# Expert blocks of 32 rows on four column quarters of TensorE instead of 64 rows on two halves

## The chip, the cores and the metric

The kernel runs on one core of a Trainium2 chip. A core has TensorE (matmuls, from SBUF into PSUM), VectorE, ScalarE and GpSimd (POOL in the profile), SyncE (SP), whose queue issues most loads and stores, and 16 DMA engines that all queues share. Each engine runs its own instruction stream in order, and the streams meet through semaphores. The metric is the device time of one execution in microseconds, the median of the runs.

## What is computed

One step of a decoder layer: projection, sparse attention beside a state-space scan, output projection, and then a mixture of 32 experts, of which every token takes two. 2048 prompt tokens and 32 sample tokens make 2080 rows and 4160 assignments. The part that the change touches, cut:

```python
def grouped_experts(xf, expert, gate, w_gate, w_up, w_down):
    # rows sorted by expert, each expert's rows padded to whole blocks
    def run(args):
        xb, e = args
        hdn = jax.nn.silu(xb @ w_gate[e]) * (xb @ w_up[e])   # 1024 -> 512, twice
        return hdn @ w_down[e]                               # 512 -> 1024
    yr = lax.map(run, (xr, blk_e)).reshape(cap, D)
    contrib = (yr.astype(jnp.float32) * row_w[:, None]).astype(xf.dtype)
    return jnp.zeros_like(xf).at[row_tok].add(contrib)
```

All of it is in float32. The block size is the kernel's own choice; the result doesn't depend on it.

## The kernel before

The stages run one after another; the change touches the last third. `mix_out` projects, normalises and routes, 128 tokens at a time. At its end VectorE counts each expert's rows, rounds them up to blocks of `BR` = 64 (`cnti`, `nb`, L2821 to L2826), gives each assignment a slot, and builds two one-hot tables, `onerow` (row within the block, L2850) and `oneblk` (block, L2853). TensorE multiplies them (L2917) into the list `rows`: which token stands in which row of which block. `blocks` holds the first block of each expert.

`experts` runs over the blocks in order, expert by expert (`over_blocks`, L2947). The engines work on neighbouring blocks at once:

- GpSimd waits until the row buffer `xg` has been read (`xt_ok`), copies the block's token numbers into `cur` (L2988) and issues two indirect DMAs (L2991), each of which fetches 32 rows of 1024 numbers as quarters of 256, one quarter per partition.
- VectorE turns `xg` in squares of 32x32 into `xT` (`turn_rows`, L3035), so that the 1024 inputs lie along the partitions. There is one `xg` and one `xT`.
- TensorE multiplies (`gate_up`, L3068): 8 steps over the inputs, and in each the two column halves, each with 64 rows as its stationary operand and 512 weight columns (256 of gate, 256 of up) as the moving one. The halves write to partitions 0 to 63 and 64 to 127 of `pgu`.
- ScalarE takes SiLU of the gate part (L2999), VectorE multiplies by the up part into `hid` (L3039), TensorE turns `hid` in two transposes (L3076), ScalarE copies the result to `hT` (L3003).
- TensorE multiplies by the down weights (`down`, L3084): 4 steps with two halves of 512 columns. VectorE copies `py` to `y` (L3045) once the stores of the block before have landed (`y_st`), and ScalarE's queue stores it in two transfers of 64 rows by 512 numbers (L3009). There is one `y`.

The order in each stream is written out. TensorE: gate/up of block b, down of block b-1, turn of the hidden rows of block b. VectorE: product of b, turn of the rows of b+1, result copy of b-1. ScalarE: SiLU of b, stores of b-1, copy of the turned hidden rows of b.

Weights are double buffered by expert (`wgu`, `wd`, even and odd). SP issues gate and up of expert e when the last gate/up of expert e-2 is done (`gu_ok`, L2967), then down when its last down product is done (`y_ok`, L2970). They come as 2 MB transfers in rows of 2 KB (gate, up) and 4 KB (down). After the last expert SP fills the unused blocks of `yslot` with zeros (L2977). `combine` then gathers each token's two result rows by slot, weighs and adds them, and applies the last norm.

Of the kernel before, what the change touches and what calls it, by code (L numbers as in the profile page):

```python
# [38 lines left out]
EPS = 1e-6  # L39
NEG = -1.0e30  # L40
LOW = -1.0e37
BR = 64
MAXBLK = 98
SHIFT = BR.bit_length() - 1
GROUP = 4
GW = GROUP * P
# [138 lines left out]
def bc(ap, shape):  # L185
    return ap.to_broadcast(list(shape))
# [2366 lines left out]
def mix_out(nc, io, keep):  # L2553
# [5 lines left out]
    with Alloc(nc, "mo") as a:  # L2559
# [30 lines left out]
        big = a.sb("big", [P, NT * 2, NEXP])  # L2590
# [5 lines left out]
        oneblk = a.sb("oneblk", [P, NT * 2, MAXBLK])  # L2596
# [121 lines left out]
        def _(v):  # L2718
# [115 lines left out]
            v.tensor_tensor(big[:], o12[:].rearrange("p t k e -> p (t k) e"), bc(base[:].unsqueeze(1), [P, 2 * NT, NEXP]), ALU.mult)  # L2834
            v.drain()
            v.tensor_reduce(slotf[:], big[:], AX.X, ALU.add)
# [11 lines left out]
            for c in range(2):  # L2848
                sl = slice(q * c, q * c + q)
                v.tensor_tensor(onerow[:, sl, :], bc(rowio[:].unsqueeze(1), [P, q, BR]), bc(lowf[:, sl].unsqueeze(2), [P, q, BR]), ALU.is_equal)  # L2850
                for i in range(q * c, q * c + q):
                    r = slice(0, rows_of(i // 2))
                    v.tensor_scalar(oneblk[r, i, :], blkio[r, :], blkf[r, i:i + 1], keep["tok"][r, i // 2:i // 2 + 1], ALU.is_equal, ALU.mult).then_inc(sm["oh_ok"], 1)  # L2853
            v.memset(keep["rows"][:, :, MAXBLK:MAXBLK + 1], 0)
            v.wait_ge(sm["map_ok"], 1)
            for q in range(4):
                for hh in range(2):
                    v.tensor_scalar(keep["rows"][32 * q:32 * q + 32, hh, 0:MAXBLK], pl[32 * hh:32 * hh + 32, 0:MAXBLK], 4.0, float(q), ALU.mult, ALU.add)
            v.drain()

        @block.tensor
        def _(pe):
# [51 lines left out]
            for i in range(2 * NT):  # L2914
                r = slice(0, rows_of(i // 2))
                pe.wait_ge(sm["oh_ok"], i + 1)
                mm = pe.matmul(pl[0:BR, 0:MAXBLK], onerow[r, i, :], oneblk[r, i, :], start=(i == 0), stop=(i == 2 * NT - 1))  # L2917
            mm.then_inc(sm["map_ok"], 1)


# [1 line left out]
def experts(nc, io, keep):  # L2922
# [5 lines left out]
    with Alloc(nc, "ex") as a:  # L2928
        wgu = [keep["ew_gu"], a.sb("wgu", [P, KD, 2, DE])]
        wd = [keep["ew_d"], a.sb("wd", [P, DE // P, D])]  # L2930
        rows = keep["rows"]
        cur = a.sb("cur", [P, 2], I32)
        xg = a.sb("xg", [P, 2, D // 4])
        xT = a.sb("xT", [P, KD, 2, 32])
        sg = a.sb("sg", [P, DE // 2])
        hid = a.sb("hid", [P, DE // 2])
        hT = a.sb("hT", [P, 2, 2, BR])
        y = a.sb("y", [P, D // 2])
        zero = a.sb("zero", [BR, D])
        pgu, ph, py = a.ps("pgu"), a.ps("ph"), a.ps("py")  # L2940
        names = ("xg_in", "xt_ok", "gu_ok", "sg_ok", "hid_ok", "h_t", "h_ok", "y_ok", "y_cp", "y_st", "zero_ok", "tail_st", "go")
# [20 lines left out]
        @block.sync  # L2962
        def _(sp):
            for e in range(1, NEXP):
                if e >= 2:
                    lo = sp.value_load(keep["blocks"][0:1, e - 1:e], min_val=1, max_val=MAXBLK)
                    sp.wait_ge(sm["gu_ok"], lo * 2)  # L2967
                load_gate_up(sp, io, wgu[e % 2], e, gu_in[e % 2])
                if e >= 2:
                    sp.wait_ge(sm["y_ok"], lo * 2)  # L2970
                load_down(sp, io, wd[e % 2], e, d_in[e % 2])

            n = sp.value_load(keep["blocks"][0:1, NEXP:NEXP + 1], min_val=1, max_val=MAXBLK)
            sp.wait_ge(sm["zero_ok"], 1)
            with sp.Fori(n, MAXBLK) as b:
                row = sp.snap(b * BR)
                sp.dma_start(io["yslot"][ds(row, BR), :], zero[:]).then_inc(sm["tail_st"], 16)  # L2977
            with sp.Fori(0, n):
                sp.sem_inc(sm["tail_st"], 16)
            sp.wait_ge(sm["tail_st"], 16 * MAXBLK)  # L2980

        @block.gpsimd
        def _(pool):
            pool.memset(zero[:], 0.0).then_inc(sm["zero_ok"], 1)
            n = pool.value_load(keep["blocks"][0:1, NEXP:NEXP + 1], min_val=1, max_val=MAXBLK)
            with pool.Fori(0, n + 1) as b:
                pool.wait_ge(sm["xt_ok"], b + 1)
                pool.tensor_copy(cur[:], rows[:, :, ds(b, 1)].squeeze(2))  # L2988
                pool.drain()
                for hh in range(2):  # L2990
                    pool.indirect_dma_start(xg[:, hh, :], None, quarters, bass.IndirectOffsetOnAxis(ap=cur[:, hh:hh + 1], axis=0)).then_inc(sm["xg_in"], 16)  # L2991

        @block.scalar
        def _(s):
            s.sem_inc(sm["y_st"], 32)

            def gate(b):
                s.wait_ge(sm["gu_ok"], 2 * b + 2)
                s.activation(sg[:], pgu[:, 0:DE // 2], ACT.Silu).then_inc(sm["sg_ok"], 1)  # L2999

            def turned_hidden(b):
                s.wait_ge(sm["h_t"], b + 1)
                s.activation(hT[:], ph[:, 0:2 * P].rearrange("p (k h t) -> p k h t", k=2, h=2), ACT.Copy).then_inc(sm["h_ok"], 1)  # L3003

            def store(b):
                row = s.snap(b * BR)
                s.wait_ge(sm["y_cp"], b + 2)
                for half in range(2):
                    s.dma_start(io["yslot"][ds(row, BR), 512 * half:512 * half + 512], y[BR * half:BR * half + BR, :]).then_inc(sm["y_st"], 16)  # L3009
# [227 lines left out]
def trunk_step(nc, io, stages=99):  # L3237
# [5 lines left out]
    with Alloc(nc, "keep") as a:  # L3243
# [86 lines left out]
```

## Time and profile before

| | before |
|---|---|
| runs, median of 3 (lowest to highest) | 3384.89 us (3375.96 to 3387.46) |
| span of the profiled execution | 3436.0 us |
| TensorE matmul, busy | 2812.0 us, 82% |
| TensorE weight load, busy | 1374.2 us, 40% |
| VectorE, busy | 1616.5 us, 47% |
| ScalarE, busy | 1040.2 us, 30% |
| GpSimd, busy | 810.3 us, 24% |
| moved by DMA | 456.08 MB, 133 GB/s over the span |

The profiled execution took 51 us longer than the median of the runs. Shares of the span are averages over stages with different limits; what a change in one stage does is read from that stage. Times in the rows below are microseconds from the span's start. A matmul in float32 stands in the trace as two records. "128*64 128x512" is a stationary operand of 128 rows and 64 columns with a moving one of 512 columns. Each record is listed with its whole passage through the array, so records overlap, and the pace is read from their starts.

### The profile page before, as it was taken

To read this page: it belongs to the slowest core of one execution; us is meant where nothing else is said; L and a number is where in the kernel's file an instruction comes from. 1 tells how busy PE (TensorE), PEld (TensorE's weight loads), DVE (VectorE), ACT (ScalarE), POOL (GpSimd) and SP (SyncE) were. 2 spreads that over 40 slices of the span, in tenths; PEclk is the share of its full clock that TensorE was granted. 3 is DMA by queue.
4 is the path that set the end of the run, shared out by engine and by line. 5 is a ranking of instruction groups with operands and counts; after the bars stand their busy time and mean duration, and the time that the engine had idled before them with its cause. 6 is when DMAs were issued, how large, how long until landed. Compare 5 with 4: busy or idle time off the path is not lost. (4 is left out here: it accounts for less than half of the span.)

```text
span 3436.0 us, 43104 instructions
## 1 busy us (share of the span) xinstructions
PE 2812.0 (82%) x14178; PEld 1374.2 (40%) x14179; DVE 1616.5 (47%) x3740; ACT 1040.2 (30%) x1887; POOL 810.3 (24%) x940
## 2 busy tenths in 40 slices
PE   7999997987945667787775668997899999999970
PEld 3545453354532334554554444443233333333320
DVE  1146467785856578888663333445111111111116
ACT  1123363562324568874453220010000000000002
POOL 1404040123540323223233320000211111111126
PEclk9999998987867767898998789998999999999985
DMA  5010101012340201100002644642788678886758
GB/s 203 29 47 30 54 24 50 10 36 72 104 129 30 61 29 33 35 29 13 13 10 91 218 147 145 213 153 69 260 289 301 230 251 280 304 293 244 266 181 332
DMA packets 239488, 456.08 MB, mean 133 GB/s; under 512 B 39212, under 2 KB 92958, under 8 KB 239342
## 3 DMA queue, kind: packets, MB, share of 16 engines
q1 hardware_dynamic: 195838, 334.50, 28.4%
q0 software_dynamic: 27872, 89.48, 8.3%
q10 hardware_dynamic: 15632, 30.29, 2.3%
q8 instruction: 75, 1.23, 0.2%
q14 instruction: 71, 0.58, 0.1%
HBM read 368.53 MB, written 85.65 MB: 132 GB/s over the span
## 5 line engine op out<-in xcount | busy, mean ns | idle before, releaser
L779 PE MATMUL pj_cm<-pj_xT,pj_w 128*64 128x512 f32 (+1 forms) x1216 | 394.8, 599 | 5.7 <-ACT pj_xst L677 3.2
L3039 DVE TENSOR_TENSOR ex_hid<-ex_sg,ex_pgu 128x256 f32<-128x256 f32 x83 | 35.0, 421 | 585.7 <-ACT ex_sg L2999 585.7
L3068 PE MATMUL ex_pgu<-pre_down_wgu,ex_xT 128*64 128x512 f32 x1312 | 292.1, 598 | 13.2 <-DVE ex_xT L3035 13.2
L3068 PE MATMUL ex_pgu<-ex_wgu,ex_xT 128*64 128x512 f32 x1344 | 297.7, 595 | 0.7 <-issue 0.7
L2221 PE MATMUL ap_SB<-keep_kT,ap_qs 64*128 64x512 f32 (+3 forms) x640 | 173.0, 634 | 105.1 <-DVE ap_m L2153 76.4
L779 PEld LDWEIGHTS pj_cm<-pj_xT,pj_w 128*64 128x64 f32 (+1 forms) x1216 | 153.2, 163 | 239.7 <-issue 229.8
L2232 PE MATMUL ap_TB<-keep_const,ap_L 128*128 128x128 f32 x1088 | 174.7, 303 | 68.9 <-ACT ap_PT L2014 48.4
L2002 ACT ACTIVATE ap_L<-ap_L,ap_nm 128x128 f32<-128x128 f32 (+15 forms) x128 | 153.2, 1197 | 194.6 <-DVE ap_nm L2158 183.7
L2232 PEld LDWEIGHTS ap_TB<-keep_const,ap_L 128*128 128x128 f32 x1088 | 128.1, 152 | 149.9 <-ACT ap_L L2002 59.2
L2991 POOL DMA_INDIRECT ex_xg<-xn,ex_cur x168 | 161.1, 959 | 104.2 <-issue 104.2
L703 ACT ACTIVATE se_U<-se_sc,se_cand 128x512 bf16<-128x512 f32 (+4 forms) x141 | 162.1, 1151 | 59.4 <-DVEq L525 59.3
L2014 ACT ACTIVATE ap_PT<-ap_TB 128x512 f32<-128x512 f32 (+3 forms) x320 | 155.3, 528 | 74.6 <-PE ap_TB L2232 73.4
L2241 PE MATMUL ap_OB<-ap_PT,keep_V 128*64 128x128 f32 x2176 | 158.2, 308 | 20.5 <-ACT ap_PT L2014 20.5
L504 DVE TENSOR_SCALAR_CACHE_REDUCE se_U<-se_sc,se_cand 128x384 bf16<-128x384 f32 (+7 forms) x162 | 165.0, 1050 | 12.6
L2241 PEld LDWEIGHTS ap_OB<-ap_PT,keep_V 128*64 128x64 f32 x2176 | 140.8, 157 | 61.3 <-ACT ap_PT L2014 40.7
L3003 ACT ACTIVATE ex_hT<-ex_ph 128x256 f32<-128x256 f32 x83 | 31.8, 383 | 440.7 <-issue 439.7
L3068 PEld LDWEIGHTS ex_pgu<-pre_down_wgu,ex_xT 128*64 128x64 f32 x1312 | 91.2, 137 | 185.0 <-issue 171.3
L3068 PEld LDWEIGHTS ex_pgu<-ex_wgu,ex_xT 128*64 128x64 f32 x1344 | 93.1, 137 | 175.4 <-issue 175.4
L2988 POOL COPY ex_cur<-pre_rows 128x2 int32 x84 | 15.4, 183 | 616.9 <-DVE ex_xT L3035 616.8
L3084 PE MATMUL ex_py<-ex_wd,ex_hT 128*64 128x512 f32 x672 | 153.1, 598 | 2.3 <-ACT ex_hT L3003 2.3
L2999 ACT ACTIVATE ex_sg<-ex_pgu 128x256 f32<-128x256 f32 x83 | 31.8, 383 | 403.0 <-PE ex_pgu L3068 403.0
L3084 PE MATMUL ex_py<-pre_down_wd,ex_hT 128*64 128x512 f32 x656 | 147.7, 592 | 0.0
(552 smaller groups left out, 4652.6 us busy)
## 6 DMA issues: line engine op xcount, KB each, us to landing
pre_down_wgu<-in_w_gate SPq DMA_DIRECT2D x16, 2048.0 KB
pre_down_wgu<-in_w_up SPq DMA_DIRECT2D x16, 2048.0 KB
pre_down_wd<-in_w_down SPq DMA_DIRECT2D x16, 2048.0 KB, 9.7
ex_wgu<-in_w_gate SPq DMA_DIRECT2D x16, 2048.0 KB
ex_wgu<-in_w_up SPq DMA_DIRECT2D x16, 2048.0 KB
ex_wd<-in_w_down SPq DMA_DIRECT2D x16, 2048.0 KB, 9.6
yslot<-ex_y ACTq DMA_DIRECT2D x166, 128.0 KB, 6.5
pj_x<-in_x_prompt SPq DMA_DIRECT2D x16, 512.0 KB, 5.3
```

The lines of the kernel that those rows point to most:

```text
L504: v.tensor_scalar(hits[s][:, 0:keys(h, s)], row_of(h, s), cand[:, s:s + 1].bitcast(F32), None, op, ALU.add, accum_out=cnt[:, s:s + 1])
L703: act_e.activation(hits[s][:, 0:keys(h, s)], row_of(h, s), ACT.Sign, bias=cand[:, s:s + 1].bitcast(F32), scale=-1.0, accum_out=cnt[:, s:s ...
L779: mm = pe.matmul(cm[u % 2][cols * n:cols * n + cols, 0:width_], w[:, k, c0:c0 + cols], xT[:, k, 0:width_], start=(k == 0), stop=(k == KD - 1))
L2002: s_.activation(L[:, u % 2, e, 0:n], L[:, u % 2, e, 0:n], ACT.Exp, bias=nm[:, h:h + 1], accum_out=rs[:, i % 2, h:h + 1]).then_inc(exp_ok, 1)
L2014: s_.activation(PT[:, e, o:o + w], TB[t % 2][:, 0:w], ACT.Copy).then_inc(pt_ok, 1)
L2221: pe.matmul(SB[:, 2 * (use % 2) + e, 0:w], qs[hs, i % 2, c, :], keep["kT"][hs, o:o + w], start=True, stop=True).then_inc(s_ok, 1)
L2232: mm = pe.transpose(TB[t % 2][:, j:j + P], L[:, u % 2, e, o + j:o + j + P], ident)
L2241: mm = pe.matmul(OB[HD * e:HD * e + HD, P * c:P * c + P], keep["V"][:, kb, HD * e:HD * e + HD], PT[:, e, P * kb:P * kb + P], start=(kb == ...
L2991: pool.indirect_dma_start(xg[:, hh, :], None, quarters, bass.IndirectOffsetOnAxis(ap=cur[:, hh:hh + 1], axis=0)).then_inc(sm["xg_in"], 16)
L3039: v.tensor_tensor(hid[:], sg[:], pgu[:, DE // 2:DE], ALU.mult).then_inc(sm["hid_ok"], 1)
L3068: mm = pe.matmul(pgu[BR * t:BR * t + BR, :], xT[:, k, :, :], wgu[par][:, k, :, 256 * t:256 * t + 256], start=(k == 0), stop=(k == KD - 1))
L3084: mm = pe.matmul(py[BR * t:BR * t + BR, :], hT[:, k % 2, k // 2, :], wd[par][:, k, 512 * t:512 * t + 512], start=(k == 0), stop=(k == 3))
```

## The change

A block has 32 rows (`BR` = 32), and there is room for 161 blocks instead of 98. One indirect DMA fetches the block, one row quarter in each of the 128 partitions, and one 32x32-square turn makes `xT`. Gate/up and down are split over four column quarters instead of two halves: each product has 32 rows as the stationary operand and 256 moving columns, and writes 32 partitions of PSUM. SiLU, the product and the copy of the turned hidden rows work on 128x128 instead of 128x256, one transpose replaces two, the result copy takes 256 columns, and the stores of a block are four transfers of 32 rows by 256 numbers. The semaphores count a product once instead of once per half, and stores by 64 instead of 32. In the routing the one-hot tables get 32 and 161 columns, `oneblk` shares memory with `big`, and the list `rows` loses its half index. The order of the streams, the buffers and the weight loads stay.

```diff
-BR = 64
-MAXBLK = 98
+BR = 32
+MAXBLK = 161
...
-                    v.tensor_scalar(oneblk[r, i, :], blkio[r, :], blkf[r, i:i + 1], keep["tok"][r, i // 2:i // 2 + 1], ALU.is_equal, ALU.mult).then_inc(sm["oh_ok"], 1)
+                    v.tensor_scalar(oneblk(r, i), blkio[r, :], blkf[r, i:i + 1], keep["tok"][r, i // 2:i // 2 + 1], ALU.is_equal, ALU.mult).then_inc(sm["oh_ok"], 1)
...
             for q in range(4):
-                for hh in range(2):
-                    v.tensor_scalar(keep["rows"][32 * q:32 * q + 32, hh, 0:MAXBLK], pl[32 * hh:32 * hh + 32, 0:MAXBLK], 4.0, float(q), ALU.mult, ALU.add)
+                v.tensor_scalar(keep["rows"][32 * q:32 * q + 32, 0:MAXBLK], pl[0:BR, 0:MAXBLK], 4.0, float(q), ALU.mult, ALU.add)
...
-        cur = a.sb("cur", [P, 2], I32)
-        xg = a.sb("xg", [P, 2, D // 4])
-        xT = a.sb("xT", [P, KD, 2, 32])
-        sg = a.sb("sg", [P, DE // 2])
-        hid = a.sb("hid", [P, DE // 2])
-        hT = a.sb("hT", [P, 2, 2, BR])
-        y = a.sb("y", [P, D // 2])
+        cur = a.sb("cur", [P, 1], I32)
+        xg = a.sb("xg", [P, D // 4])
+        xT = a.sb("xT", [P, KD, BR])
+        sg = a.sb("sg", [P, P])
+        hid = a.sb("hid", [P, P])
+        hT = a.sb("hT", [P, 4, BR])
+        y = a.sb("y", [P, D // 4])
...
-                    sp.wait_ge(sm["gu_ok"], lo * 2)
+                    sp.wait_ge(sm["gu_ok"], lo)
                 load_gate_up(sp, io, wgu[e % 2], e, gu_in[e % 2])
                 if e >= 2:
-                    sp.wait_ge(sm["y_ok"], lo * 2)
+                    sp.wait_ge(sm["y_ok"], lo)
...
-                pool.tensor_copy(cur[:], rows[:, :, ds(b, 1)].squeeze(2))
+                pool.tensor_copy(cur[:], rows[:, ds(b, 1)])
                 pool.drain()
-                for hh in range(2):
-                    pool.indirect_dma_start(xg[:, hh, :], None, quarters, bass.IndirectOffsetOnAxis(ap=cur[:, hh:hh + 1], axis=0)).then_inc(sm["xg_in"], 16)
+                pool.indirect_dma_start(xg[:], None, quarters, bass.IndirectOffsetOnAxis(ap=cur[:, 0:1], axis=0)).then_inc(sm["xg_in"], 16)
...
-                s.activation(sg[:], pgu[:, 0:DE // 2], ACT.Silu).then_inc(sm["sg_ok"], 1)
+                s.activation(sg[:], pgu[:, 0:P], ACT.Silu).then_inc(sm["sg_ok"], 1)
...
-                for half in range(2):
-                    s.dma_start(io["yslot"][ds(row, BR), 512 * half:512 * half + 512], y[BR * half:BR * half + BR, :]).then_inc(sm["y_st"], 16)
+                for q in range(4):
+                    s.dma_start(io["yslot"][ds(row, BR), 256 * q:256 * q + 256], y[BR * q:BR * q + BR, :]).then_inc(sm["y_st"], 16)
...
-                v.wait_ge(sm["y_st"], 32 * b + 32)
-                v.tensor_copy(y[:], py[:]).then_inc(sm["y_cp"], 1)
+                v.wait_ge(sm["y_st"], 64 * b + 64)
+                v.tensor_copy(y[:], py[:, 0:D // 4]).then_inc(sm["y_cp"], 1)
...
-                    for t in range(2):
-                        mm = pe.matmul(pgu[BR * t:BR * t + BR, :], xT[:, k, :, :],
-                                       wgu[par][:, k, :, 256 * t:256 * t + 256], start=(k == 0), stop=(k == KD - 1))
-                        if k == KD - 1:
-                            mm.then_inc(sm["gu_ok"], 1)
+                    for t in range(4):
+                        mm = pe.matmul(pgu[BR * t:BR * t + BR, 0:2 * P], xT[:, k, :],
+                                       wgu[par][:, k, :, P * t:P * t + P], start=(k == 0), stop=(k == KD - 1))
+                mm.then_inc(sm["gu_ok"], 1)
...
-                for k in range(2):
-                    mm = pe.transpose(ph[:, k * P:(k + 1) * P], hid[:, k * P:(k + 1) * P], ident)
-                mm.then_inc(sm["h_t"], 1)
+                pe.transpose(ph[:, 0:P], hid[:], ident).then_inc(sm["h_t"], 1)
...
                 for k in range(4):
-                    for t in range(2):
-                        mm = pe.matmul(py[BR * t:BR * t + BR, :], hT[:, k % 2, k // 2, :],
-                                       wd[par][:, k, 512 * t:512 * t + 512], start=(k == 0), stop=(k == 3))
-                        if k == 3:
-                            mm.then_inc(sm["y_ok"], 1)
+                    for t in range(4):
+                        mm = pe.matmul(py[BR * t:BR * t + BR, 0:D // 4], hT[:, k, :],
+                                       wd[par][:, k, 256 * t:256 * t + 256], start=(k == 0), stop=(k == 3))
+                mm.then_inc(sm["y_ok"], 1)
```

## Rows read from the trace of the kernel before

**Rows 1.** Stage window: us; PE, PEld, DVE, ACT, POOL busy; clock; DMA share; GB/s.

```profile
2432.00:3316.00 884.00, 883.24 (x4082) 291.51 (x4084) 141.15 (x244) 62.23 (x163) 172.17 (x246) 1.00 0.77 266
```

**Rows 2.** Table of waits, 2432 to 3316: who <- whom, total us, times, longest.

```profile
POOL ex_cur L2988 <- DVE ex_xT L3035: 611.3, 82, 8.3
...
DVE ex_y L3045 <- PE ex_py L3084: 165.2, 81, 2.1
...
DVE ex_xT L3035 <- DMA ex_xg<-xn,ex_cur: 1.7, 3, 0.7
```

**Rows 3.** Timeline from 2709 to 2725: start, us, engine, line [idle before <-releaser].

```profile
2709.51 3.60 PE L3084 MATMUL ex_py<-pre_down_wd,ex_hT 128*64 128x512 f32 x16
...
2709.75 0.38 ACT L2999 ACTIVATE ex_sg<-ex_pgu 128x256 f32<-128x256 f32 x1 [4.86 <-PE ex_pgu L3068]
...
2710.17 0.42 DVE L3039 TENSOR_TENSOR ex_hid<-ex_sg,ex_pgu 128x256 f32<-128x256 f32 x1 [7.01 <-ACT ex_sg L2999]
2710.51 0.70 DVE L3035 STREAM_TRANSPOSE ex_xT<-ex_xg 128x512 f32<-128x512 f32 x1
2711.37 0.18 POOL L2988 COPY ex_cur<-pre_rows 128x2 int32 x1 [7.48 <-DVE ex_xT L3035]
2712.49 0.97 POOL L2991 DMA_INDIRECT ex_xg<-xn,ex_cur  x1 [0.94 <-issue]
2713.04 0.44 PE L3076 MATMUL ex_ph<-keep_const,ex_hid 128*128 128x128 f32 x2
2713.28 0.69 DVE L3045 COPY ex_y<-ex_py 128x512 f32<-128x512 f32 x1 [2.07 <-PE ex_py L3084]
2713.41 7.09 PE L3068 MATMUL ex_pgu<-ex_wgu,ex_xT 128*64 128x512 f32 x32
...
2714.15 1.13 ACTq L3009 DMA_DIRECT2D yslot<-ex_y  x2
...
2720.33 3.60 PE L3084 MATMUL ex_py<-pre_down_wd,ex_hT 128*64 128x512 f32 x16
...
2724.00 0.37 SPq L195 DMA_DIRECT2D pre_down_wd<-in_w_down  x1
```

**Rows 4.** Timeline of TensorE in the sample attention: products on 32-column quarters.

```profile
1911.08 1.95 PE L2542 MATMUL as_OB<-as_V,as_PT 128*32 128x128 f32 x64
```

**Rows 5.** Groups by line and shape: xcount | busy us, mean ns | idle before.

```profile
L2014 ACT ACTIVATE ap_PT<-ap_TB 128x128 f32<-128x128 f32 x32 | 8.4, 278 | 1.5 <-PE ap_TB L2232 1.5
...
L2793 DVE STREAM_TRANSPOSE mo_xnT<-mo_xq 128x256 f32<-128x256 f32 x1 | 0.4, 446 | 0.1
...
L3045 DVE COPY ex_y<-ex_py 128x512 f32<-128x512 f32 x83 | 57.4, 691 | 174.6 <-PE ex_py L3084 174.6
...
L2853 DVE TENSOR_SCALAR mo_oneblk<-mo_blkio,mo_blkf,keep_const 128x98 f32<-128x98 f32 x32 | 7.9, 323 | 0.0
```

**Rows 6.** DMA queues (packets, MB, share): 2712.4:2717.0, 2717.0:2718.7, 2735.1:2737.3; gathers are q0.

```profile
q1 hardware_dynamic: 809, 1.65, 100.6%
...
q0 software_dynamic: 68, 0.21, 32.0%
...
q0 software_dynamic: 60, 0.18, 36.8%
```

**Rows 7.** Stores of L3009, landing: issued 2703 to 2705, then 2714 to 2716.

```profile
DMA to landing us min/median/max: 2.6/2.7/2.9
...
DMA to landing us min/median/max: 6.2/6.9/7.6
```

**Rows 8.** Window 2711 to 2724, and the down loads of the DMA issues.

```profile
2711.00:2724.00 13.00, 13.00 (x61) 4.13 (x58) 1.94 (x4) 0.77 (x2) 2.97 (x5) 1.00 0.99 360
...
pre_down_wd<-in_w_down SPq DMA_DIRECT2D x16, 2048.0 KB, 9.7
```

**Rows 9.** Timeline at the stage's end, and the window behind that wait.

```profile
3322.42 5.35 PE L3084 MATMUL ex_py<-ex_wd,ex_hT 128*64 128x512 f32 x16 [2.29 <-ACT ex_hT L3003]
...
3322.50:3325.90 3.40, 3.40 (x10) 0.96 (x12) 0.00 (x0) 0.00 (x0) 0.00 (x0) 0.50 0.18 42
```

More of the change, by code:

```diff
@@ L2589, in mix_out @@
         cnti = a.sb("cnti", [P, NEXP], I32)
-        big = a.sb("big", [P, NT * 2, NEXP])
+        OWN = 27
+        spare = a.sb("spare", [P, (2 * NT - OWN) * MAXBLK])
+        big = spare[:, 0:2 * NT * NEXP].rearrange("p (i e) -> p i e", e=NEXP)
         slotf = a.sb("slotf", [P, NT * 2])
@@ L2595, in mix_out, with oneblk @@
         blki, blkf = a.sb("blki", [P, NT * 2], I32), a.sb("blkf", [P, NT * 2])
-        oneblk = a.sb("oneblk", [P, NT * 2, MAXBLK])
+        ownblk = a.sb("ownblk", [P, OWN, MAXBLK])
+        def oneblk(r, i):
+            return ownblk[r, i, :] if i < OWN else spare[r, (i - OWN) * MAXBLK:(i - OWN + 1) * MAXBLK]
         tp = a.ps("tp")
@@ L2833, in _ @@
             v.drain()
-            v.tensor_tensor(big[:], o12[:].rearrange("p t k e -> p (t k) e"), bc(base[:].unsqueeze(1), [P, 2 * NT, NEXP]), ALU.mult)
+            v.tensor_tensor(big, o12[:].rearrange("p t k e -> p (t k) e"), bc(base[:].unsqueeze(1), [P, 2 * NT, NEXP]), ALU.mult)
             v.drain()
-            v.tensor_reduce(slotf[:], big[:], AX.X, ALU.add)
+            v.tensor_reduce(slotf[:], big, AX.X, ALU.add)
             v.drain()
@@ L2852, in _ @@
                     r = slice(0, rows_of(i // 2))
-                    v.tensor_scalar(oneblk[r, i, :], blkio[r, :], blkf[r, i:i + 1], keep["tok"][r, i // 2:i // 2 + 1], ALU.is_equal, ALU.mult).then_inc(sm["oh_ok"], 1)
-            v.memset(keep["rows"][:, :, MAXBLK:MAXBLK + 1], 0)
+                    v.tensor_scalar(oneblk(r, i), blkio[r, :], blkf[r, i:i + 1], keep["tok"][r, i // 2:i // 2 + 1], ALU.is_equal, ALU.mult).then_inc(sm["oh_ok"], 1)
+            v.memset(keep["rows"][:, MAXBLK:MAXBLK + 1], 0)
             v.wait_ge(sm["map_ok"], 1)
             for q in range(4):
-                for hh in range(2):
-                    v.tensor_scalar(keep["rows"][32 * q:32 * q + 32, hh, 0:MAXBLK], pl[32 * hh:32 * hh + 32, 0:MAXBLK], 4.0, float(q), ALU.mult, ALU.add)
+                v.tensor_scalar(keep["rows"][32 * q:32 * q + 32, 0:MAXBLK], pl[0:BR, 0:MAXBLK], 4.0, float(q), ALU.mult, ALU.add)
             v.drain()
@@ L2916, in _ @@
                 pe.wait_ge(sm["oh_ok"], i + 1)
-                mm = pe.matmul(pl[0:BR, 0:MAXBLK], onerow[r, i, :], oneblk[r, i, :], start=(i == 0), stop=(i == 2 * NT - 1))
+                mm = pe.matmul(pl[0:BR, 0:MAXBLK], onerow[r, i, :], oneblk(r, i), start=(i == 0), stop=(i == 2 * NT - 1))
             mm.then_inc(sm["map_ok"], 1)
@@ L2987, in _ @@
                 pool.wait_ge(sm["xt_ok"], b + 1)
-                pool.tensor_copy(cur[:], rows[:, :, ds(b, 1)].squeeze(2))
+                pool.tensor_copy(cur[:], rows[:, ds(b, 1)])
                 pool.drain()
-                for hh in range(2):
-                    pool.indirect_dma_start(xg[:, hh, :], None, quarters, bass.IndirectOffsetOnAxis(ap=cur[:, hh:hh + 1], axis=0)).then_inc(sm["xg_in"], 16)
+                pool.indirect_dma_start(xg[:], None, quarters, bass.IndirectOffsetOnAxis(ap=cur[:, 0:1], axis=0)).then_inc(sm["xg_in"], 16)
         @block.scalar
         def _(s):
-            s.sem_inc(sm["y_st"], 32)
+            s.sem_inc(sm["y_st"], 64)
             def gate(b):
-                s.wait_ge(sm["gu_ok"], 2 * b + 2)
-                s.activation(sg[:], pgu[:, 0:DE // 2], ACT.Silu).then_inc(sm["sg_ok"], 1)
+                s.wait_ge(sm["gu_ok"], b + 1)
+                s.activation(sg[:], pgu[:, 0:P], ACT.Silu).then_inc(sm["sg_ok"], 1)
             def turned_hidden(b):
                 s.wait_ge(sm["h_t"], b + 1)
-                s.activation(hT[:], ph[:, 0:2 * P].rearrange("p (k h t) -> p k h t", k=2, h=2), ACT.Copy).then_inc(sm["h_ok"], 1)
+                s.activation(hT[:], ph[:, 0:P].rearrange("p (k t) -> p k t", k=4), ACT.Copy).then_inc(sm["h_ok"], 1)
             def store(b):
@@ L3024, in _ @@
             store(n - 1)
-            s.wait_ge(sm["y_st"], n * 32 + 32)
+            s.wait_ge(sm["y_st"], n * 64 + 64)
             s.sem_inc(sm["go"], 1)
@@ L3033, in turn_rows @@
             def turn_rows(b):
-                v.wait_ge(sm["xg_in"], 32 * b + 32)
-                v.transpose(xT[:].rearrange("p k h t -> p h k t"), xg[:].rearrange("p h (k t) -> p h k t", t=32)).then_inc(sm["xt_ok"], 1)
+                v.wait_ge(sm["xg_in"], 16 * b + 16)
+                v.transpose(xT[:], xg[:].rearrange("p (k t) -> p k t", t=32)).then_inc(sm["xt_ok"], 1)
             def hidden(b):
                 v.wait_ge(sm["sg_ok"], b + 1)
-                v.tensor_tensor(hid[:], sg[:], pgu[:, DE // 2:DE], ALU.mult).then_inc(sm["hid_ok"], 1)
+                v.tensor_tensor(hid[:], sg[:], pgu[:, P:2 * P], ALU.mult).then_inc(sm["hid_ok"], 1)
                 turn_rows(b + 1)
             def rows_done(b):
-                v.wait_ge(sm["y_ok"], 2 * b + 2)
-                v.wait_ge(sm["y_st"], 32 * b + 32)
-                v.tensor_copy(y[:], py[:]).then_inc(sm["y_cp"], 1)
+                v.wait_ge(sm["y_ok"], b + 1)
+                v.wait_ge(sm["y_st"], 64 * b + 64)
+                v.tensor_copy(y[:], py[:, 0:D // 4]).then_inc(sm["y_cp"], 1)
             def first(b, par, j, begins):
@@ L3294, in trunk_step @@
         with Alloc(nc, "pre") as b:
-            keep["rows"] = b.sb("rows", [P, 2, MAXBLK + 1], I32)
+            keep["rows"] = b.sb("rows", [P, MAXBLK + 1], I32)
             keep["wo"], keep["wo_in"] = b.sb("wo", [P, KD, D]), b.sem("wo_in")
```

## The prediction

> **What bounds the kernel now.** I read the stage's windows first. In the expert stage TensorE is busy for 883.24 of 884 us at the full clock [rows 1], so it sets the pace there. The table of waits for the same stretch agrees: POOL waits 611.3 us for the turned rows and the result copy 165.2 for down, all of it TensorE's beat, while the turn of the rows waits for its gather 1.7 us in all, in 3 places [rows 2]. Then the timeline of one block gives the beat [rows 3]: gate/up starts at 2713.41, the down product of the block before at 2720.33 (first at 2709.51), the turn of the hidden rows at 2713.04. From down to down that is 10.82 us: 6.9 of gate/up (sixteen matmul pairs), 3.5 of down, 0.4 of turn and its gaps. The copy of the result ran 83 times, once a block [rows 5], so the stage is 83 x 10.82 = 898 us.
>
> The other thing to see in that timeline are two rings that go round once a block, since `xg` and `y` have one buffer each. The gather ring: turned rows (ends 2711.21) - POOL copy (2711.37) - indirect DMA (2712.49, then a second) - landing - next turn. The store ring: result copied (ends 2713.97) - stores issued on ScalarE's queue (2714.15) - landing - next copy. Both take less than 10.82 us now, so nobody sees them.
>
> **How many blocks.** The routing of the reference's own inputs, counted, gives 83 blocks of 64 rows, as the trace has, and 147 of 32 rows, 4.6 an expert instead of 2.6.
>
> **TensorE's part.** Gate/up becomes 32 products of 256 columns instead of 16 of 512, down 16 instead of 8, the turn one instead of two. Whether four column quarters really run at once is shown elsewhere in this trace: 64 matmul records of 128 columns on 32-column quarters take 1.95 us [rows 4], or 0.122 us for each four. Today's two halves of 512 columns take 0.43 us per pair (6.9/16); 256 columns in four quarters should take half, 0.215, and twice the row of 128 columns is 0.244, the upper end. Two records to a product: 16 fours for gate/up and 8 for down, 3.44 + 1.72, and 0.3 for the turn: 5.5 us a block (5.9 + 0.3 at the upper end: 6.2). TensorE alone: 147 x 5.5 = 809 us, 89 us less than now.
>
> **The small steps.** SiLU and the copy of the turned hidden rows go to 128x128: 278 ns by the row for that shape [rows 5], from 0.38; the turn of the rows to 128x256: 0.45 instead of 0.70 [rows 3, 5]; the copy of the result to 256 columns, about the 0.42 that a 256-wide VectorE step takes now [rows 3]. SiLU and the product with it (0.24 after gate/up as at 2709.51 to 2709.75, then 0.28 and 0.3) still end inside the 1.72 us of down: nothing, with 0.9 us of cover. The hidden rows are tighter: after down, the wait to the result copy (2713.28 less the end of down's issue, 2709.51 + 3.43), that copy, four stores and the ScalarE copy come to 0.34 + 0.42 + 0.18 + 2.4 + 0.3 = 3.7 us, and TensorE needs them after turn and gate/up, 0.3 + 3.44 = 3.74. Nothing is left over; a slip of 0.2 us on every block would be 30 us, and stays in the range. The routing's 34 one-hot rows get 161 columns instead of 98 at 323 ns each now [rows 5]; half as much again would be 5 us, fewer row copies and a narrower `onerow` give some back: taken as nothing. The zero rows on SP's queue follow the last weight load and are fewer bytes: nothing. The first block needs one indirect DMA less (0.97), the stage's last block two store issues more (1.1): nothing.
>
> **The gather ring, per block.** 0.16 to POOL's copy, 1.12 to the indirect DMA, 0.97 for its issue [rows 3], landing, 0.1 to wake, 0.45 to turn. The landing is what differs. With no weights on the way, 60 packets of two gathers have gone 2.2 us after the first issue ended (2735.10) [rows 6]; a lone gather in 2.2 makes the ring 5.0 us, under 5.5. With a weight load in flight the gather issued at 2712.49 (ended 2713.46) has no packet until 2717.0, only weights do; 68 packets follow by 2718.7 [rows 6]. So a lone gather lands between 3.5 and 5.2 us after its issue; I take 4.9, near the end where the packets were seen. The ring under load: 2.8 + 4.9 = 7.7 us (6.3 to 8.0).
>
> **The store ring, per block.** One block now stores 32 rows in four transfers of 32 KB instead of 64 rows in two of 128 KB, and ScalarE issues them one after another: two take 1.13 us [rows 3], so the fourth starts 1.9 after the first. Copy 0.42, hand-over 0.18, 1.9, landing, 0.1 to wake. A late landing holds VectorE at the result copy, and behind it in VectorE's order stand the next product with SiLU and the next turn of rows, for which TensorE waits. Landing without load is 2.6 to 2.9 us, under load 6.2 to 7.6 [rows 7]. Ring without load: 5.2 to 5.5, just at TensorE's beat. Under load the smaller transfer has less data but the same queue ahead: its floor is the unloaded 2.6 plus the 2.7 us by which a lone gather lands later under load (4.9 against 2.2), 5.3; its ceiling is 7.6. I take 5.7, nearer the floor because the data part shrinks four times. Ring under load: 2.6 + 5.7 = 8.3 us (7.9 to 10.2).
>
> Here a rule of the Trainium skill speaks against the change: "DMA: Bandwidth & Descriptors", section "Rules for kernel authors", says to coalesce many small transfers, since under 64 KB one pays mostly overhead; 128 KB become 32 KB here. The same page, section "Anatomy of one DMA", puts a transfer at a fixed 2.0 us plus bytes at 436 GB/s, an estimate of 2.1 us for 32 KB; the unloaded rows come near it, the loaded ones do not. By that figure the sum would be TensorE's 809 us alone (first rival).
>
> **How long the load lasts.** Each expert brings three transfers of 2 MB. Gate and up go out when gate/up of the expert's last block is done, here ahead of the down at 2709.51 [rows 3]; the DMA engines were 0.99 busy for 2711 to 2724 at 360 GB/s in all [rows 8]; down was held back by the down product until 2724.00 [rows 3] and landed in 9.7 us, the median of its kind [rows 8]. After the change that product comes sooner, within 9 us, and the third load lines up behind the first two. 6.29 MB at 360 GB/s is 17.5 us; the two stretches added, less 2 us of start, are 20. I take 18.3 of an expert's 4.6 x 5.5 = 25 us. So 18.3/8 = 2.3 blocks of each expert run at the rings' pace and the rest at TensorE's. The rings run beside each other; the first block of a load issued its transfers before the load was under way, so I take 7.8 us as the mean slow block, between the two rings and nearer the gather's.
>
> **Sum.** 31 loads x 2.3 blocks x (7.8 - 5.5) = 164 us on top of 809: 973 against 898, +75 us. The profiled span is 3436.0, so 3511 there; it lies 51 us over the median of the runs, which I leave as it is: 3384.9 + 75 = 3460 us. Ends: rings at 7.0 and 2.5 blocks give 116, +27; rings at 9.0 and 2.2 blocks give 239, +150.
>
> **The rivals.**
> 1. *Faster: TensorE sets the pace.* If the small transfers land under load about as they do without it, both rings stay at or under 5.5 and the stage is 809: 3296 us. It decides where 31 x 2.3 x (P - 5.5) = 89, at a ring of P = 6.75 us, that is a gather landing within 3.9 us and a fourth store within 4.1 under load. For it: the gather's floor of 3.5. Against it: no packet of the gather before 3.5 us, and 6.2 us as the quickest of the loaded stores read here. 0.07 for the whole gain; 0.13 for rings between 5.9 and 7.0, -62 to +27 us. The first of these is what the page's figure above would give.
> 2. *Slower still: stores land as late as today, and the waits cost the clock.* With a landing of 7.6 the store ring is 10.2, 2.0 blocks are slow, 31 x 2.0 x 4.7 = 291, +200. And after a wait of 2.29 us near the stage's end the granted clock was 0.50, the 1.2 of 1.2 and 2.4 GHz, and the same down product took 5.35 instead of 3.60 us [rows 9]. The rings would open such waits ahead of down in each load; one spell a load is 1.75 x 31 = 54 us, where TensorE is not waiting anyway. Against: a fourth of the data per transfer. +150 to +250 us: 0.12.
> 3. *The quarters do not overlap by four.* At two at a time a block of 32 rows costs 10.6 us: 147 x 10.6 - 898 = +660, 4045 us. The 64 records speak against it [rows 4]. 0.01.
>
> **How the numbers follow.** The forecast, +27 to +150 around +75, has 0.67. A measurement of this kernel can tell about 0.3%, 10 us. Faster: 0.07 and somewhat over half of the 0.13 between, 0.15. Same: 0.03. Slower: 0.67 + 0.12 + 0.01 and the rest of the between, 0.82. The range that leaves out no more than 0.2 drops rival 1, the between cases below -25, half of rival 2 and rival 3: 3360 to 3570. The forecast's own range is 3412 to 3535.
>
> **What would show it.** In the trace after: gate/up on 32-column quarters, a record about every 54 ns, and the turn once a block, or the TensorE part is wrong. Block starts 5.5 us apart in the last blocks of an expert and 7 to 8.5 in the first ones, with the weight load inside those; the result copy waiting for a store or the turn of the rows for a gather, each over 100 us in the table of waits where the one was never seen and the other had 1.7. Fourth stores landing in 5 to 6.5 us, gathers in 4.5 to 5.2. If no block is longer than 6 us, the rings are wrong and rival 1 holds; if all blocks are, the unloaded ring or the 3.7 us against 3.74 was mis-sized; a granted clock under 1.00 in the stage is rival 2.

## The result and the profile after

| | before | after |
|---|---|---|
| runs, median (lowest to highest) | 3385.23 us (3375.96 to 3387.46) | 3445.99 us (3443.34 to 3447.57) |
| ratio, 95% interval | | 1.0183 (1.0168 to 1.0199) |
| span of the profiled execution | 3436.0 us | 3445.8 us |
| from the first instruction of the expert stage to the first of `combine` | 921.7 us | 984.4 us |

The change costs 61 us. The two profiled stages differ by 62.7, so the whole difference lies in the expert stage. The two spans differ by 10 only because the profiled execution of before took 52 us longer ahead of that stage, in code that the change leaves alone: its experts began at 2412.0 us, those of after at 2359.7, and in the profile of e6 below, with the code of before up to there, at 2354.9. That is the 51 us by which the first span lay over its median.

The stage's window, answering [rows 1]; the columns are us, then PE, PEld, DVE, ACT and POOL busy, the granted clock, the DMA share and GB/s:

```profile
2380.00:3325.00 945.00, 831.68 (x13960) 465.13 (x13956) 158.61 (x432) 79.57 (x287) 166.59 (x288) 0.98 0.67 242
```

TensorE, busy for all but 0.8 us of [rows 1], now stands for 113 of 945 us, and its clock is 0.98 instead of 1.00. For what, the table of waits of the same stretch says (who waited for whom, total us, times, longest), answering [rows 2]:

```profile
DVE ex_xT L3039 <- DMA ex_xg<-xn,ex_cur: 138.7, 69, 3.0
...
PE ex_pgu L3072 <- DVE ex_xT L3039: 84.3, 60, 2.2
...
PE ex_pgu L3072 <- issue: 25.6, 31, 1.1
DVE ex_y L3049 <- DMA yslot<-ex_y: 8.9, 27, 1.1
...
PE ex_py L3085 <- ACT ex_hT L3007: 3.2, 3, 2.3
```

The turn of the rows waits for its gather 69 times where it did 3 times, and 60 of these waits reach TensorE. The result copy waits for a store for only 8.9 us. And TensorE stands 31 times, once at each change of expert, for nothing that the profile shows.

The timeline shows both kinds of block, answering [rows 3] (start, duration, engine, line, operation; in brackets idle time before it and what ended that). First two blocks without a load, of which the second is the expert's last and releases the load at 2714.21, then the first block of the next expert and the start of its second:

```profile
2704.91 3.66 PE L3072 MATMUL ex_pgu<-ex_wgu,ex_xT 128*32 128x256 f32 x64
...
2708.39 1.91 PE L3085 MATMUL ex_py<-ex_wd,ex_hT 128*32 128x256 f32 x32
...
2710.23 0.33 PE L3078 MATMUL ex_ph<-keep_const,ex_hid 128*128 128x128 f32 x1
...
2710.49 3.66 PE L3072 MATMUL ex_pgu<-ex_wgu,ex_xT 128*32 128x256 f32 x64
...
2714.21 0.37 SPq L191 DMA_DIRECT2D ex_wgu<-in_w_gate  x1
...
2714.73 0.44 DVE L3039 STREAM_TRANSPOSE ex_xT<-ex_xg 128x256 f32<-128x256 f32 x1
2715.33 0.18 POOL L2993 COPY ex_cur<-pre_rows 128x1 int32 x1 [3.57 <-DVE ex_xT L3039]
...
2716.35 0.97 POOL L2995 DMA_INDIRECT ex_xg<-xn,ex_cur  x1 [0.84 <-issue]
2716.66 1.90 ACTq L3013 DMA_DIRECT2D yslot<-ex_y  x4
...
2716.75 3.66 PE L3072 MATMUL ex_pgu<-pre_down_wgu,ex_xT 128*32 128x256 f32 x64 [0.62 <-issue]
...
2722.07 0.33 PE L3078 MATMUL ex_ph<-keep_const,ex_hid 128*128 128x128 f32 x1
2722.20 0.37 SPq L195 DMA_DIRECT2D ex_wd<-in_w_down  x1
2722.56 0.45 DVE L3039 STREAM_TRANSPOSE ex_xT<-ex_xg 128x256 f32<-128x256 f32 x1 [1.49 <-DMA ex_xg<-xn,ex_cur]
...
2723.06 3.66 PE L3072 MATMUL ex_pgu<-pre_down_wgu,ex_xT 128*32 128x256 f32 x64 [0.66 <-DVE ex_xT L3039]
```

Without a load a block takes 2710.49 - 2704.91 = 5.58 us: 64 records of gate/up in 3.48 us, 54 ns each, 1.84 of down, 0.26 of turn. Under the load the gather whose issue ended at 2717.32 was there for the turn at 2722.56, 5.2 us later, and from turn to turn it is 7.83 us (2714.73 to 2722.56; 7.8 in the median of the waiting turns). From the packets of all gathers: 63 with over 250 GB/s of weights beside them landed 4.65 us after their issue (median; 4.3 to 7.0), 54 with none 1.52. The first packet went 3.46 us after the issue under load and 0.72 without. From the last packet to a turn that waited for it are 0.57 us. The fourth stores landed 5.32 us after their start under load (4.9 to 5.9), 1.7 without, and a result copy that waited for them began 0.02 later. So the gather ring is 0.16 + 1.02 + 0.97 + 4.65 + 0.57 + 0.45 = 7.8 us under load, and the store ring, with stores issued 0.48 apart, 0.42 + 0.18 + 1.44 + 5.32 + 0.02 = 7.4. The gather's is the longer one, by 0.4 us, and the waits name it too.

### The profile page after: what moved, and what is told of

The parts are those of the page before. It is cut to its first block and busy times, and to the rows that moved or that the text cites. A ratio compares the mean times of both kernels' runs of the same rounds, so it can differ in the third digit from the quotient of the medians.

```text
span 3445.8 us, 66091 instructions
## 1 busy us (share of the span) xinstructions
PE 2743.2 (80%) x24287; PEld 1539.3 (45%) x24288; DVE 1633.2 (47%) x3928; ACT 1058.4 (31%) x2015; POOL 808.2 (23%) x984
## 5 line engine op out<-in xcount | busy, mean ns | idle before, releaser
L3072 PE MATMUL ex_pgu<-pre_down_wgu,ex_xT 128*32 128x256 f32 x4800 | 289.1, 395 | 66.2 <-DVE ex_xT L3039 57.3
L3043 DVE TENSOR_TENSOR ex_hid<-ex_sg,ex_pgu 128x128 f32<-128x128 f32 x147 | 42.4, 288 | 583.3 <-ACT ex_sg L3003 583.3
L3072 PE MATMUL ex_pgu<-ex_wgu,ex_xT 128*32 128x256 f32 x4608 | 272.0, 389 | 54.8 <-DVE ex_xT L3039 38.0
L3007 ACT ACTIVATE ex_hT<-ex_ph 128x128 f32<-128x128 f32 x147 | 40.8, 278 | 691.8 <-issue 691.1
L3072 PEld LDWEIGHTS ex_pgu<-pre_down_wgu,ex_xT 128*32 128x32 f32 x4800 | 154.8, 114 | 177.0 <-DVE ex_xT L3039 63.8
L3072 PEld LDWEIGHTS ex_pgu<-ex_wgu,ex_xT 128*32 128x32 f32 x4608 | 147.0, 112 | 157.0 <-DVE ex_xT L3039 43.7
L2993 POOL COPY ex_cur<-pre_rows 128x1 int32 x148 | 27.0, 183 | 672.4 <-DVE ex_xT L3039 672.3
L3085 PE MATMUL ex_py<-pre_down_wd,ex_hT 128*32 128x256 f32 x2400 | 144.8, 382 | 2.4 <-ACT ex_hT L3007 2.3
L2046 DVE TENSOR_SCALAR_CACHE_REDUCE ap_marks<-ap_sc,ap_cand 128x1664 bf16<-128x1664 f32 (+1 forms) x72 | 143.3, 2029 | 0.9
L3085 PE MATMUL ex_py<-ex_wd,ex_hT 128*32 128x256 f32 x2304 | 138.6, 381 | 3.6 <-ACT ex_hT L3007 3.5
```

The source lines that it names most:

```text
L2046: v.tensor_scalar(hits[s][:, 0:keys(s)], row_of(s), cand[:, s:s + 1].bitcast(F32), None, op, ALU.add, accum_out=cnt[:, s:s + 1])
L3072: mm = pe.matmul(pgu[BR * t:BR * t + BR, 0:2 * P], xT[:, k, :], wgu[par][:, k, :, P * t:P * t + P], start=(k == 0), stop=(k == KD - 1))
L3085: mm = pe.matmul(py[BR * t:BR * t + BR, 0:D // 4], hT[:, k, :], wd[par][:, k, 256 * t:256 * t + 256], start=(k == 0), stop=(k == 3))
```

## The experiments

Theory A: the gather ring sets the slow blocks. Rivals: B, the store ring does; C, neither, the load slows TensorE itself; D, the gather is late for a reason other than the load.

| run | median us | expert stage us |
|---|---|---|
| after | 3446.0 | 984.4 |
| e1 loops in pairs only | 3447.4 | 982.9 |
| e2 two `xg` | 3406.6 | 948.4 |
| e3 two `y` | 3448.4 | 975.9 |
| e4 two of both | 3333.7 | 875.4 |
| e5 after, no load | 3336.2 | 870.8 |
| e6 before, no load | 3382.7 | 921.3 |
| e7 slower gather | 3470.3 | 1009.7 |
| e8 e4, bounds loaded early | 3336.1 | 876.1 |

The kernel before took 3382 to 3383 us beside them.

**e1, the control.** Two row buffers get a semaphore each, and then the code must know whether a block is odd or even. VectorE and ScalarE don't need the experts, so their loops were written over pairs of blocks; block 2g + m has buffer m.

```diff
-            over_blocks(v, first, rest)
+            def step(g, m, begins):
+                hidden(g, m)
                 if not begins:
+                    rows_done(g - 1 + m, 1 - m)
+            over_pairs(v, step, rows_done)
```

> Control. Only the loops of ScalarE and VectorE are written in pairs of blocks, so that a block's buffer number is fixed in the code; there is still one row buffer and one result buffer. All theories: no change, 3446 us within 10, an expert stage of about 984 us, about 76 of the 147 blocks longer than 5.8 us.

Measured 3447.4 us, ratio 1.0196 (1.0167 to 1.0226) to before: no change that the times show, so what follows is due to the buffers.

**e2, two row buffers.** `fetch(b, m)` waits until block b - 2 is turned (`xt_ok` begins at 2 instead of 1) and fetches block b into `xg[:, m]`.

```diff
-        xg = a.sb("xg", [P, D // 4])
+        xg = a.sb("xg", [P, 2, D // 4])
...
-            with pool.Fori(0, n + 1) as b:
+            def fetch(b, m):
                 pool.wait_ge(sm["xt_ok"], b + 1)
...
+            with pool.Fori(0, (n + 1) // 2) as j:
+                fetch(2 * j, 0)
+                fetch(2 * j + 1, 1)
```

> Two row buffers, so that a gather may be under way while the block before it waits to be turned; still one result buffer. The slow blocks of the changed kernel cost 76 x (7.67 - 5.58) = 159 us. Theory A, the gather ring sets them and the store ring (0.42 + 0.18 + 1.29 + 5.3 + 0.1 = 7.3 us under load) lies just below it: the wait of the turn for its gather (138.7 us now) goes, the wait of the result copy for a store takes its place, 76 x (7.3 - 5.58) = 131 us stay, about 3418 us. Theory A2, the gather ring alone, the stores being no limit: 3290 us. Theory B, the store ring sets them: no change, 3446 us. Theory C, neither ring, but the load slows TensorE or its clock: no change, 3446 us.

Measured 3406.6 us, ratio 1.0066 (1.004 to 1.0092): 39 of 112 us gained, nearest to theory A's 3418. The waits of its stage:

```profile
DVE ex_y L3065 <- DMA yslot<-ex_y: 199.4, 79, 5.4
...
PE ex_py L3095 <- ACT ex_hT L3029: 63.7, 48, 6.0
```

No row names the gather any more. The result copy waits for stores 79 times, and these copies are 7.4 us apart in the median, the store ring; ScalarE's copy of the turned hidden rows stands in its order behind those stores, and TensorE waits there. B and C are wrong for the changed kernel, which would not have moved. The "1.29" of the expectation is too small; the stores go out 0.48 apart, 1.44 in all. It also prices the slow blocks too high, at 159 us; after less e4 gives 109.

**e3, two result buffers.**

```diff
-        y = a.sb("y", [P, D // 4])
+        y = a.sb("y", [P, 2, D // 4])
...
-                v.wait_ge(sm["y_st"], 64 * b + 64)
+                v.wait_ge(y_st[m], 64 * g + 64)
```

> Two result buffers, still one row buffer. Theory A, the gather ring sets the slow blocks: only the 8.9 us go that the result copy waits for stores now, 3437 to 3446 us, slow blocks still 7.5 us or more. Theory B, the store ring sets them: down to 3290 us. Theory C: 3446 us.

Measured 3448.4 us, ratio 1.0199 (1.017 to 1.0229): no gain that the times show, as A has it. The profiled execution was the fastest of four, 3428.4 us, with 8 gate/ups over 4 us where the changed kernel has 13 (the clock, below). That is some 9 us, the 8.5 by which its stage in the table is the shorter one; the waits for the turn did not shrink.

```profile
DVE ex_xT L3050 <- DMA ex_xg<-xn,ex_cur: 139.2, 67, 4.3
...
PE ex_pgu L3077 <- DVE ex_xT L3050: 85.8, 60, 3.4
```

The gather's waits are those of the changed kernel.

**e4, both.** The edits of e2 and e3 together.

> Two row buffers and two result buffers. Theories A and B: both rings are off the path and every block takes TensorE's 5.58 us, also under a weight load; a stage of 147 x 5.58 = 820 us, some 159 us less than the changed kernel: about 3287 us, 98 below the kernel before. Theory C, the load itself slows TensorE or what it waits for: blocks under load stay above 7 us and the time above 3400.

Measured 3333.7 us, ratio 0.9864 (0.9835 to 0.9892): 112 us below the changed kernel and 50 below the one before. Window and waits of the stage, and TensorE at a change of expert, with a weight load issued at 2609.89:

```profile
2380.00:3205.00 825.00, 795.66 (x13774) 451.64 (x13773) 151.81 (x426) 78.74 (x284) 164.09 (x284) 1.00 0.77 276
```

```profile
PE ex_pgu L3085 <- issue: 25.4, 31, 1.1
...
PE ex_py L3098 <- ACT ex_hT L3031: 3.9, 1, 3.9
```

```profile
2611.49 0.33 PE L3091 MATMUL ex_ph<-keep_const,ex_hid 128*128 128x128 f32 x1
...
2612.39 3.66 PE L3085 MATMUL ex_pgu<-pre_down_wgu,ex_xT 128*32 128x256 f32 x64 [0.57 <-issue]
...
2617.96 3.66 PE L3085 MATMUL ex_pgu<-pre_down_wgu,ex_xT 128*32 128x256 f32 x64
...
2623.54 3.66 PE L3085 MATMUL ex_pgu<-pre_down_wgu,ex_xT 128*32 128x256 f32 x64
```

The blocks are 5.58 us apart in the middle of a load: C is out. 147 x 5.58 = 820 is 55 short of the 875 us of the stage, and my 3287 us was 47 too low. About 27 of them are the stops at the 31 changes of expert (25.4 by the table), 0.57 us ahead of even experts and 1.1 ahead of odd ones, in the changed kernel's table too and overlooked in the expectation; most of the rest is the first and the last block.

**e5 and e6, no weight load.**

```diff
-                load_gate_up(sp, io, wgu[e % 2], e, gu_in[e % 2])
+                if e == 1:
+                    load_gate_up(sp, io, wgu[e % 2], e, gu_in[e % 2])
+                else:
+                    sp.sem_inc(gu_in[e % 2], 32)
...
+                    sp.sem_inc(d_in[e % 2], 16)
```

> The changed kernel, one row buffer and one result buffer, without the weight loads of experts 2 to 31: their blocks work with the weights of experts 0 and 1. The gather landed 1.5 us after its issue where no load was on the way, so its ring is 0.16 + 1.0 + 0.97 + 1.5 + 0.1 + 0.45 = 4.2 us, and the store ring 0.42 + 0.18 + 1.29 + 1.7 + 0.1 = 3.7 us. Theory A, the weight load makes the gather land late: no wait for a gather is left, every block takes 5.58 us but for the 0.57 to 1.13 us at each change of expert, and the time is that with both buffers doubled, 3334 us. Theory D, the gather ring is late for another reason (POOL's own steps, the turn behind the product on VectorE), load or not: the waits stay, 3440 us or more.

> The kernel before (64 rows, two halves) without the weight loads of experts 2 to 31. All theories on the changed kernel agree that TensorE sets every block here with 10.8 us and that the load is hidden: 3384 us within 10, blocks still 10.8 us. If the load cost TensorE anything in the kernel before too, the blocks get shorter.

e5: 3336.2 us, as e4; one wait for a gather is left, and the clock is back at 1.00:

```profile
PE ex_pgu L3078 <- issue: 25.2, 31, 1.1
...
DVE ex_xT L3045 <- DMA ex_xg<-xn,ex_cur: 1.0, 1, 1.0
```

```profile
2380.00:3215.00 835.00, 808.75 (x14034) 459.86 (x14030) 154.22 (x434) 80.13 (x289) 167.31 (x289) 1.00 0.17 49
```

So without the load the single buffers are enough, and D is out. e6: 3382.7 us, ratio 1.0002 (0.9985 to 1.0019), blocks 10.8 us as in [rows 3], and TensorE busy all but 0.35 us:

```profile
2380.00:3250.00 870.00, 869.65 (x4022) 286.91 (x4020) 139.69 (x242) 61.69 (x161) 168.06 (x241) 1.00 0.18 53
```

In the kernel before, the same load cost nothing. Beside an equal load one kernel loses 110 us and the other none. The ring of 7.8 us is longer than the block of 5.58; in the kernel before the ring, with its two indirect DMAs, stayed under the block of 10.8 but for 3 waits, 1.7 us in all [rows 2].

**e7, a longer gather ring.**

```diff
                 pool.tensor_copy(cur[:], rows[:, ds(b, 1)])
                 pool.drain()
+                pool.tensor_copy(cur[:], rows[:, ds(b, 1)])
+                pool.drain()
```

> The changed kernel with POOL's copy of the row numbers and its drain made twice, which lengthens the gather ring alone by x; from the start of the copy to the indirect DMA it is 1.0 us now, so x should be 0.5 to 1.0. Theory A: in each of the 60 to 76 blocks under load that wait for their gather x is added, and with no load the ring of 4.2 + x stays under 5.58 us and nothing is: 3446 + 68 x, that is 3480 to 3514 us. Theory B (the store ring) and theory C (neither ring): 3446 us.

Measured 3470.3 us, ratio 1.0274 (1.0238 to 1.0309). The added step was smaller than thought:

```profile
2707.55 0.18 POOL L2993 COPY ex_cur<-pre_rows 128x1 int32 x1 [5.58 <-DVE ex_xT L3041]
2707.96 0.18 POOL L2995 COPY ex_cur<-pre_rows 128x1 int32 x1 [0.23 <-issue]
2708.90 0.97 POOL L2997 DMA_INDIRECT ex_xg<-xn,ex_cur  x1 [0.76 <-issue]
```

From copy to indirect DMA 1.35 instead of 1.02, x = 0.33. The formula gives 3446 + 68 x 0.33 = 3468; B and C gave 3446. It came that near partly by luck, for the clock has a share that the formula leaves out. Over the whole stage TensorE's waits for the turn grew from 84 to 101 us:

```profile
PE ex_pgu L3074 <- DVE ex_xT L3041: 101.1, 61, 2.5
```

That is 17 of the 24 us. And 19 gate/ups took over 4 us, 13 in the changed kernel, which is some 9 us more.

**e8, the stop at a change of expert.** TensorE's two loads of an even expert's first and last block are moved behind the first gate/up of the expert before (`then`).

```diff
                 gate_up(b, par)
+                after = then() if then else None
                 if not begins:
                     down(b - 1, 1 - par)
```

> Both buffers doubled, and on TensorE the two loads of an even expert's first and last block are moved ahead: from its start to behind the first gate/up of the odd expert before it. With both buffers doubled TensorE stands at every change of expert, 0.57 us ahead of the even experts and 1.07 to 1.13 us ahead of the odd ones, and waits there for nothing that the profile shows. Theory E, the loads of the bounds cost this, as TensorE's products of 54 ns are too short to cover them: the 0.57 us ahead of the even experts goes (15 times, 9 us, 3325 instead of 3334 us), unless it shows up again at the new place; the 1.1 us ahead of the odd ones stays. Theory F, it is the change of loop (the code jumps) or the wait for weights: 0.57 us stays, 3334 us.

Measured 3336.1 us, ratio 0.986 (0.9835 to 0.9884): no gain that the times show. In the trace:

```profile
PE ex_pgu L3085 <- issue: 16.8, 16, 1.1
DVE ex_xT L3058 <- DMA ex_xg<-xn,ex_cur: 13.6, 11, 2.5
...
PE ex_pgu L3085 <- DVE ex_xT L3058: 5.5, 5, 1.7
```

```profile
2651.01 3.66 PE L3085 MATMUL ex_pgu<-ex_wgu,ex_xT 128*32 128x256 f32 x64 [1.06 <-issue]
2654.75 1.93 PE L3098 MATMUL ex_py<-pre_down_wd,ex_hT 128*32 128x256 f32 x32
...
2678.93 0.33 PE L3091 MATMUL ex_ph<-keep_const,ex_hid 128*128 128x128 f32 x1
2679.19 1.07 PE L3085 MATMUL ex_pgu<-pre_down_wgu,ex_xT 128*32 128x256 f32 x16
```

The stop ahead of even experts is gone, 31 stops became 16, so the loads were what made it. But at the new place down starts 3.74 us after gate/up instead of 3.48: 0.26 of the 0.57 came back. That leaves 15 x 0.31 = 5 us of gain, and the rest of the table takes it away: five waits for the turn, 5.5 us, where e4 has none. So even two row buffers did not take the gather out of the way in every block. GpSimd itself stood between its copy and the indirect DMA for 374 us in e8's window and 304 in e4's, against 121 in the changed kernel's; why wasn't taken apart. What the 1.1 us ahead of odd experts hold beside two such loads wasn't tried.

## Why the prediction was right

The forecast was 3460 us and the time is 3446.0: the stage +75 predicted, +62.7 in the profiles. The mechanism is the predicted one, rings of single buffers that the shorter block uncovers, but TensorE's term was 38 us too small and the waits' term 55 too large. These partly cancel, so that the time came within 14 us of the forecast is in part luck.

- **TensorE's part: right, with a term left out.** 54 ns a record and one turn a block were named. The block takes 5.58, not 5.5: 147 x 0.08 = 12 us. Left out were the stops at a change of expert, 27 us. In the kernel before they can't be seen (its blocks are 10.8 us there too): the same two loads of a register cost nothing beside products of 512 columns in two halves and 0.57 us beside those of 54 ns. That the longer products cover them is the likely reason; no run varies their length alone. "Small steps: nothing" asked what VectorE, ScalarE and POOL do, not what TensorE's own instruction stream does. With these, TensorE alone is 847 us, not 809.
- **The gather ring: right.** 7.7 us predicted, 7.8 measured, with two terms off that cancel: landing and POOL were 0.35 too much, and the "0.1 to wake", for which no row was given, is 0.57. The landing comes from the packets of [rows 6]: a gather on a queue of its own got none for 3.5 us while weights went, and 3.46 is what it is after the change. The Trainium skill, "DMA: Bandwidth & Descriptors", section "Queues, rings and completion order", says that a DMA engine takes turns between its queues a packet at a time. No run here shows how long such a turn lasts, so this is not shown to be the cause of the 3.46 us. "Anatomy of one DMA", a section of the same page of the Trainium skill, puts a DMA that GpSimd issues at 2.0 us plus bytes at 436 GB/s, an estimate of 2.3 us for 128 KB. Counted from the start of the issue the gathers took 2.5 us without a load, near it, and 5.6 under one. The prediction took the figure for ScalarE's stores as well, which the section doesn't speak of; they took 1.7 and 5.3.
- **The store ring: over-sized, and one of its signs wrong.** 8.3 us predicted, 7.4 measured. The issue spacing was taken from 128 KB stores (0.64 us) and is 0.48 for 32 KB; the landing was set at 5.7 and is 5.32, the floor that the prediction worked out. "The result copy waiting for a store over 100 us" is therefore wrong: 8.9. The ring was real, though: with the gather's waits gone it cost 74 us (e2 less e4).
- **How long: nearly right.** From the issue of gate (2714.21) to down's landing (12.3 after 2722.20) are 20.3 us, predicted 18.3 within 17.5 to 20; its two stretches, 13.0 and 9.7 less 2, add up to 20.7 and not to 20. Waiting blocks are 60, two a load and not 2.3, because the first block's gather was already out.
- **What a slow block costs: over-sized.** This is the largest error of the sum. The prediction let each slow block pay the whole ring, 7.8 - 5.5 = 2.3 us. The second wait of a load comes near that, 2.0 us in the median, but the first is only 0.8. The turn of the rows runs ahead of gate/up, by 0.9 us within an expert and 1.6 at a change (2715.17 to 2716.75 above), and the first late gather eats that lead first: at 2723.06 TensorE waits 0.66 us for it. So 60 waits cost 84 us, 1.4 each.
- **The sum.** Predicted 164 us of waits. Measured as after less e4, 109: 89 of gaps ahead of gate/up (the table has 84.3 in its window), 20 of gate/ups at the lower clock (23 less the 3 that e4 has too), which the sum had left to rival 2. 809 + 164 = 973 is within 2% of 847 + 109 = 956, with 38 too little in its first term and 55 too much in its second; with either error alone the forecast would have been 3498 or 3405 us.
- **Rival 2 was in part there.** It priced the clock at 54 us, one spell a load. One such spell, behind a wait of 1.97 us for the turn, then in the same columns as the stage's window above its clock and that of a stretch without load for comparison:

```profile
2697.65 5.35 PE L3072 MATMUL ex_pgu<-ex_wgu,ex_xT 128*32 128x256 f32 x64 [1.97 <-DVE ex_xT L3039]
...
2697.70:2701.00 3.30, 3.30 (x36) 1.72 (x40) 0.40 (x1) 0.28 (x1) 1.16 (x2) 0.56 1.00 389
2705.00:2708.00 3.00, 3.00 (x60) 1.80 (x64) 0.32 (x1) 0.28 (x1) 0.97 (x1) 1.00 0.28 87
```

The granted clock was 0.56, near the 1.2 of 1.2 and 2.4 GHz, and 36 records went in 3.3 us instead of 60 in 3.0. 13 gate/ups took over 4 us in the changed kernel, 23 us in all with the shorter spells, each behind a wait of 1.8 us or more; in e4 and e5 it is one. 17 waits of over 1.7 us were followed by none, and what tells the two apart was not found. The rival's other half, stores landing in 7.6 us, did not come.
- **Rival 1** needed a gather landing within 3.9 us under load; the fastest of 63 took 4.3.
- **3.7 against 3.74 us for the hidden rows**: TensorE waited for them 3 times, 3.2 us in all. The routing: from its first instruction to the experts' first 343.9 us after, 343.2 in e6. Nothing, as said.

Open: how the 35 us come together by which the changed kernel, where the gather ring sets the pace, loses more than e2, where the store ring does (109 against 74). 20 of them are the clock (one slow gate/up in e2), and the gather ring is 0.4 us longer; the rest was not taken apart.

## What to carry to other kernels

A buffer that goes round once a block is sized by the block's time: whoever makes blocks shorter must write down each ring's length under the heaviest load beside it and compare it with the new block, not with the old one. Blocks that run ahead of the ring have a lead, and the first late transfer is paid out of it. Two rings of nearly one length must be widened together; either alone showed 39 us or nothing here, both 112. And what an engine's own instruction stream does between blocks counts too: loads of loop bounds that cost nothing beside blocks of 10.8 us were in the 27 us of stops beside those of 5.58.

## What the runs showed of the hardware

- 128 KB by an indirect DMA landed in 1.5 us with no weights on the way and in 4.65 beside 2 MB weight transfers; 32 KB stores on ScalarE's queue in 1.7 and 5.3. The load added 3.1 and 3.6 us, and 4.2 to the 128 KB stores of the kernel before (2.7 and 6.9 [rows 7]).
- From the last packet of a gather to a VectorE step that waited for it are 0.57 us (median of 71 in the profile of after).
- A store of 32 KB keeps ScalarE's queue for 0.32 us and the next comes 0.48 after it; of 128 KB 0.49 and 0.64.
- Two loads of a register ahead of a product stopped TensorE for 0.57 us (e4), and 0.26 of it where they stood behind a gate/up (e8).
- Four column quarters of 32 keep with 256 columns the pace that they had with 128 in [rows 4]: 54 ns a record, against 30 for half the columns.
- A gate/up behind a wait of 1.97 us ran at a granted clock of 0.56 and took 5.35 us instead of 3.66; 13 of 147 took over 4 us.
